# One core of Trainium2, two transformer blocks: transposes ahead of scores in three attentions, two spreads of head roots a few blocks later

**Trace summary.** The page is one execution under the profiler, slowest core; times in us unless marked ns, Lnnn a source line. Parts: engine busy times, 40 slices in busy tenths (PEclk is TensorE's granted clock), DMA queues, the critical chain, the costliest instruction groups (busy, mean ns, idle before and its releaser), DMA issues. The chain is left out here.

```text
span 1874.9 us, 24767 instructions
## 1 busy us (share of the span) xinstructions
PE 1863.6 (99%) x8868; PEld 1495.6 (80%) x8868; DVE 1066.4 (57%) x1742; ACT 742.3 (40%) x1248; POOL 60.0 (3%) x104
## 2 busy tenths in 40 slices
PE   9999999999999999999999999999999999999999
PEld 7777778888888888888888888656777888888887
DVE  6677556756766666733334457766785673333332
ACT  5455445433232233422323334446655352322221
POOL 0001000001111100000000010100000000000000
PEclk9999999999999999999999999999999999999999
DMA  5221223447767563332332332211112333233332
GB/s 185 80 64 59 68 68 113 127 143 219 231 222 225 181 217 107 96 101 93 98 99 92 112 101 90 80 57 46 57 50 75 91 100 96 95 101 91 100 111 91
DMA packets 57853, 207.71 MB, mean 111 GB/s; under 512 B 6640, under 2 KB 6768, under 8 KB 57776
## 3 DMA queue, kind: packets, MB, share of 16 engines
q1 hardware_dynamic: 46800, 167.67, 28.6%
q0 software_dynamic: 10976, 39.00, 6.6%
HBM read 204.48 MB, written 2.10 MB: 110 GB/s over the span
## 5 line engine op out<-in xcount | busy, mean ns | idle before, releaser
L1682 DVE TENSOR_TENSOR LO<-RAW,HI 128x1024 fp32r<-128x1024 f32 x310 | 379.1, 1223 | 401.3 <-ACT HI L1200 399.5
L489 PE MATMUL PS<-XH,HI 128*128 128x512 f32 x1432 | 565.3, 395 | 0.1
L491 PE MATMUL PS<-XH,LO 128*128 128x512 f32 x1432 | 558.2, 390 | 0.0
L490 PE MATMUL PS<-XL,HI 128*128 128x512 f32 x1432 | 557.8, 390 | 0.0
L1200 ACT ACTIVATE HI<-RAW 128x1024 fp32r<-128x1024 f32 x310 | 327.7, 1059 | 524.1 <-PE PS L491 507.9
L489 PEld LDWEIGHTS PS<-XH,HI 128*128 128x128 f32 x1432 | 268.9, 188 | 62.5 <-issue 7.8
L491 PEld LDWEIGHTS PS<-XH,LO 128*128 128x128 f32 x1432 | 268.8, 188 | 57.0
L490 PEld LDWEIGHTS PS<-XL,HI 128*128 128x128 f32 x1432 | 269.2, 188 | 53.7
L489 PE MATMUL PS<-HIDH,HI 128*128 128x512 f32 x528 | 205.5, 389 | 0.0
L491 PE MATMUL PS<-HIDH,LO 128*128 128x512 f32 x528 | 205.5, 389 | 0.0
L490 PE MATMUL PS<-HIDL,HI 128*128 128x512 f32 x528 | 205.5, 389 | 0.0
(11 more groups left out here) (414 smaller groups left out, 2119.1 us busy)
## 6 DMA issues: line engine op xcount, KB each, us to landing
RAW<-weights SPq DMA_DIRECT2D x311, 512.0 KB, 3.5
ADA<-ada POOLq DMA_DIRECT2D x72, 512.0 KB, 4.7
X<-x_in SPq DMA_DIRECT2D x4, 512.0 KB, 6.7
y_out<-X SPq DMA_DIRECT2D x8, 256.0 KB, 4.6
COND<-condition POOLq DMA_DIRECT2D x1, 512.0 KB, 4.5
SQC<-squares SPq DMA_DIRECT2D x1, 320.0 KB, 9.3
TAB_P<-positions POOLq DMA_DIRECT2D x1, 256.0 KB, 5.0
POS<-positions POOLq DMA_DIRECT2D x1, 256.0 KB, 3.7
```

Of the source, the lines that this page charges most:

```text
L489: mm(bank, a, moving[0][:, t, :], start=start, stop=False)
L490: mm(bank, a, moving[1][:, t, :], start=False, stop=False)
L491: ins = mm(bank, z, moving[0][:, t, :], start=False, stop=stop)
L1682: V.tensor_tensor(LO[n0 % 3][:], RAW[n0 % 3][:], HI[n0 % 3][:].bitcast(F32), ALU.subtract)\
```

**Timings so far.**

| | us |
|---|---|
| runs, median of 3 | 1885.13 |
| lowest, highest | 1881.28, 1886.20 |
| profiled execution | 1876.59 |
| its span | 1874.9 |
| TensorE busy in it | 1863.6 |
| VectorE, ScalarE busy | 1066.4, 742.3 |

**Computes.**

```python
z = h @ w_in
fq = rms_norm(fq.reshape(B, S, FOX_HEADS, HEAD_DIM), fox_qk_g[0])
fk = rms_norm(fk.reshape(B, S, FOX_HEADS, HEAD_DIM), fox_qk_g[1])
ya = fox_attention(fq, fk, fv, log_f).reshape(B, S, FOX_WIDTH)
dq = partial_rope(rms_norm(dq..., dsa_qk_g[0]), cos_a, sin_a)
...
yb = dsa_attention(dq, dk, dv, iq, ik, iw, top_k)
merged = jax.nn.sigmoid(ga) * (ya @ w_br_fox) + jax.nn.sigmoid(gb) * (yb @ w_br_dsa)
```

**Modification.** In all three later attentions TensorE does the transposes of step t-1 before the scores of step t, and ScalarE the copies of the transposes before the exponentials. VectorE's order in the attentions is as it was. In the second projection the spread of group 0 moves from step 9, block 6 to step 10, block 2, with VectorE's four products (from the end of step 9 to step 10, ahead of the rotation). The second half of group 2's spread and its two products move from step 18 to step 19. Group 1's spread and the first half of group 2's are written in another way and stay in steps 13 and 17.

```diff
-                    if j - 1 in GROUP_STEPS:
-                        g = GROUP_STEPS.index(j - 1)
-                        amid[6] = lambda g=g: spread_rows(g, range(4) if g < 2 else range(2))
-                    if j == GROUP_STEPS[2] + 2:
+                    if j == GROUP_STEPS[0] + 2:
+                        amid[2] = lambda: spread_rows(0, range(4))
+                    if j == GROUP_STEPS[1] + 1:
+                        amid[6] = lambda: spread_rows(1, range(4))
+                    if j == GROUP_STEPS[2] + 1:
+                        amid[6] = lambda: spread_rows(2, range(2))
+                    if j == GROUP_STEPS[2] + 3:
                         amid[2] = lambda: spread_rows(2, range(2, 4))
...
                 for t in range(NPAIR):
+                    if t >= 1:
+                        pair_turn(a, t - 1)
                     if a != 3 or t:
                         pair_scores(a, t)
-                    if t >= 1:
-                        pair_turn(a, t - 1)
...
+                    if 1 <= t < NPAIR + 1:
+                        n = keys(a, t - 1)
+                        for r in range(2):
+                            act.wait_ge(sem("pt"), AFTER[a] + 2 * t - 1 + r)
+                            if r == 0 and STEPS[a] + t >= 3:
+
+                                act.wait_ge(sem("pair_pv"), STEPS[a] + t - 2)
+                            A(at_["PT"][2 * ((t - 1) % 2) + r][:, 0:n], PS[:, 3 + r, 0:n], ACT.Copy).then_inc(sem("pt_copied"), 1)
                     if t < NPAIR:
                         n = keys(a, t)
                         for u in (2 * t, 2 * t + 1):
...
-                    if 1 <= t < NPAIR + 1:
-                        n = keys(a, t - 1)
...
-                    if j == GROUP_STEPS[2] + 2:
+                    if j == GROUP_STEPS[0] + 2:
+                        for c in range(4):
+                            norm_chunk(0, c)
+                    if j == GROUP_STEPS[2] + 3:
                         norm_chunk(2, 2)
                         norm_chunk(2, 3)
...
-                    if j - 1 in GROUP_STEPS:
+                    if j - 1 in GROUP_STEPS[1:]:
                         g = GROUP_STEPS.index(j - 1)
                         for c in range(4 if g < 2 else 2):
                             norm_chunk(g, c)
```

**After the run.** Run time stayed within half a per cent, up by 0.28%.

The changed kernel takes 1886.06 us (median of 20 runs, 1884.04 to 1892.02), the kernel before, run beside it, 1882.84 us (20 runs, 1876.77 to 1886.20). The ratio is 1.0028, with a 95% interval of 1.0017 to 1.0039: slower by 5.3 us (3.2 to 7.3). The forecast was 1892.4 us, a ratio of 1.0039 to the 1885.13 us known then, within 1885 to 1898. The profiled execution took 1885.97 us; its span is 1884.0 us, 9.1 us longer than before. The median lies 6.3 us under the forecast one; only 2.3 us of that is the starting value (1885.13 as the median of three runs, 1882.84 as that of 20), and the rest is taken up under "The sum".

The account below looks back on a forecast made before the run. TensorE, busy 1863.6 of 1874.9 us, was taken as the bound. Second projection -3.1, attention 2 +8.5, attention 1 0, attention 3 +0.8, edges +1.1 make +7.3 us on the 1885.1 median: 1892.4 us, range 1885 to 1898.

Parts of the forecast that it names:

- Group 0's spread: Second projection: the later spread removes a 2.05 us wait, 0.5 us returns at group 1; gain 1.55 us (0.8 to 2.1).
- Group 2's second half: Second projection: one step later, the 1.43 us wait for VectorE's products goes; gain 1.5 us, zero if last sums come late.
- Attention 2: Transposes would wait for weighed tiles in ten steps, 1.17 us in step 14; 8.5 us lost in all.
- The likeliest case: Whole kernel: the forecast itself, slower by 7.3 us (band +5.7 to +9.5); chance 0.54.
- Rival 1: Attentions: half the loss absorbed, costing 3 to 8.7 us with edges instead of 10.4; net 0 to +5.6 us; chance 0.24.
- rival 2: Attentions: ScalarE's own queue held up the weighing, so the waits vanish; -2.0 us, 1883.1; chance 0.12.
- ScalarE's copies: Attentions: copies ahead of exponentials delay them up to 0.6 us in odd steps, hidden by VectorE's selection round and split.
- rival 3: Attentions 2, 3: exponentials lose 0.5 us in 8 odd steps; group 0's gain also lost; +12.9 us, 1898.0; chance 0.08.
- Attentions 1 and 3: Attention 1 loses nothing; attention 3 loses its deepest shortfall, 0.8 us at step 5 (0.3 to 2.5).
- The edges: Attentions: switching between kinds of matmul costs 0 to 0.05 us in each of 45 steps; 1.1 us taken (0 to 2.3).
- Rival 4: Attention 2: short waits lower the granted clock, half the attention at 1.2 GHz costing some 21 us; about 1913; chance 0.02.
- The sum: Whole kernel: all terms together +7.3 us, profiled execution 1883.9, median 1892.4 us, slower by 0.39%.

Follow-up runs that it names:

- Experiment 3: The changed kernel with both selection rounds of each attention 2 step behind the reciprocals instead of one ahead of them: 1875.88 us, ratio 0.9972 to the kernel before.
- experiment 4: The changed kernel with ScalarE's old order (exponentials, then copies of the transposes) and TensorE's new order: 1885.41 us, ratio 1.0027 to the kernel before.
- experiment 6: The changed kernel with TensorE's old order (scores, then transposes) in the later attentions, ScalarE's new order kept: 1875.02 us, ratio 0.9965 to the kernel before.
- Experiment 5: The changed kernel with the old order of TensorE and ScalarE in attention 2 alone: 1875.85 us, ratio 0.9969 to the kernel before.
- experiment 8: The kernel before with both later spreads, and attention 2's selection rounds both behind the reciprocals, old order in all attentions: 1874.16 us, ratio 0.9955 to before.

**Why the prediction was right.**

**What bounds the kernel.** Right: TensorE does, and each microsecond of wait made or removed appeared in the stages.

**Group 0's spread.** Right in mechanism, and a little too dear. The forecast had the split at 1178.8, the products at 1180.0, group 1's reciprocal ending at 1198.2, and 0.5 us of wait coming back. In the changed trace the same point of the program lies 1.78 us later (1.60 of that stands there since before attention 1); so the split was due at 1180.58 and ran at 1180.37, and the reciprocal was due at 1199.98 and ended at 1199.72. TensorE was due at 1199.48, and could have started at 1199.49. The reciprocal was worked out 0.26 us too late, and the returned wait is 0.29 us (0.22 on the list), not 0.5.

**Group 2's second half.** Right: the 1.43 us are gone, no index sum is late, and attention 2 still waits 0.5 us for the last relu. Together -3.4 against -3.1.

**Attention 2.** The likeliest case held, down to the steps that lose: 0, 1, 2, 3, 6, 7, 10, 11, 14 and 15, and none of the others. Rival 1 had the attentions with their edges at 3 to 8.7 us; by the stages they cost 10.9. Experiment 3 shows the cause by taking it away, and experiments 4 and 6 exclude ScalarE's queue (rival 2). Mis-sized is the sum, 9.7 instead of 8.5 us. Step 14 shows where from. Forecast were 0.99 us of wait for the first tile and 0.17 for the second. Measured: from the last gate matmul's start to the first transpose 1.28 us, which is 1.05 more than the usual 0.23; 0.12 us more than the usual 0.11 in front of the second tile's first transpose; and, unforeseen, 0.17 in place of 0.11 us from each tile's first transpose to the next one, 0.12 us in all. That makes 1.29, and the step lost 1.26. So the waits themselves were read rightly, and what was left out is that a restart costs something beside its wait. The same reading of all ten steps gives 8.7 us of new wait (forecast 8.5) and about 1.0 us of restarts: 0.11 us in eight steps, half of it in step 0, nothing new in step 15, where TensorE had waited before too. Single steps were off by -0.05 to +0.21 us.

**ScalarE's copies.** Right that they hide: 0.4 us of gain in the new order, nothing lost in the old one. The 0.5 us in each of eight odd steps of rival 3 are excluded by experiments 4 and 6.

**Attentions 1 and 3.** Attention 1 has no wait, as said. Attention 3 lost 1.0 us by its sixth step and nothing behind it, the shape of a deepest shortfall and not of a sum; forecast 0.8 at step 5. Its waits are too short for the list. That VectorE's lateness in front of step 5 is the cause is read from the trace; no run takes it away. Experiment 5 shows only that attention 2 isn't.

**The edges.** Too dear: 1.1 us forecast, 0 to 2.3 as bounds. The steps of attention 2 without a wait differ from before by -0.04 to +0.02 us, and all of attention 1 by 0.26. The gate's first matmul starts 0.03 us after the second mask matmul; before it started 0.03 us after the last transpose (step 14: 0.029 us), and not the 0.11 that the prediction set against it, so there was nothing to lose at this edge. The 0.20 us from a transpose to 64-row scores, taken from the first attention's values, is what the changed trace has (0.203 us from the last transpose's start to the first score's). About 0.3 us would have been right.

**Clock.** Rival 4 fell: with its ten steps of short waits, attention 2 had a granted clock of 1.00. The prediction left the clock out of the second projection, and there it may have mattered the other way (the counts above).

**The sum.** 7.3 forecast, 7.5 by stages, 7.3 by the lowest runs and 7.6 by the runs at equal clock. That it is so close is luck in part: the errors (+1.2 in attention 2, +0.2 in attention 3, -0.3 in the projection, -0.8 or so in the edges) nearly cancel. The medians differ by 3.2 us and the ratio says 5.3 (3.2 to 7.3). Taken alone, the ratio lies in rival 1's band (0 to +5.6) and just under the 5.7 us that the prediction called the least that can be told from no change; it is the stages that speak for the forecast. The forecast carried the difference of one profiled execution, whose before had no half-clock stretch (clock 1.000), over to a median, and the runs of before lie higher above their lowest (6.1 us) than those of the changed kernel (2.0 us). With the 2.3 us by which three runs had the median of before too high, that is the whole distance between 1892.4 and 1886.06.

**What to carry to other kernels.**

When an engine has no idle time, a new order on it can't win in that stretch; look up what the old order covered, and compare for each step the end of the supplying chain with the start of the work that asks for it. Where the asker is moved forward, find what stands in front of the supply on its own engine and isn't part of it: here one selection round ahead of two reciprocals, and moving that round gave back attention 2's 9.7 us (0.5 of them by a wait that the old order had too). Compare runs at the same granted clock where the medians of two kernels can hold different shares of it. Split a change with two places into its halves before judging it: here one gained 3.3 us and the other lost 10.9.

**What the runs showed of the hardware.**

**Half-clock stretches in the middle of dense work.** In some executions the granted clock fell to 0.5, which is 1.2 GHz, for 3.41, 6.83 or 10.24 us. Of the ten profiles, seven have one of 3.41 us and one has 6.83 us near 111 to 113 us; three of these also have one of 10.24 us near 755 us, and the order alone one of 3.41 us near 1248; before and the spreads alone have none. The stretch near 755 us, first with the half clock (kernel of experiment 8), then without (spreads alone):

```profile
755.20:765.40 10.20, 10.20 (x36) 8.77 (x35) 3.26 (x10) 2.46 (x6) 0.11 (x1) 0.50 0.18 41
```

```profile
755.20:765.40 10.20, 10.20 (x56) 8.70 (x56) 5.74 (x11) 3.95 (x8) 0.00 (x0) 1.00 0.19 61
```

TensorE shows no idle time in either. A stretch costs a little less than half its length: from start to start against before, the one near 112 us took 1.5 to 1.6 us where it was 3.41 us long and 3.1 where it was 6.83, and the one of 10.24 us took 4.8.

At the first two places the program is the same in all ten profiles, with a fall of the clock or without. Near 755 us it had not waited since 740 us, but the last 2.2 us were matmuls of a single column (kernel of experiment 8):

```profile
752.52 0.95 PE L573 MATMUL PS<-SQC,RB 128*128 128x1 f32 x8
753.33 1.03 PE L578 MATMUL PS<-SQC,T 128*128 128x1 f32 x8
754.22 0.58 PE L515 MATMUL PS<-SQC,RB 128*128 128x1 f32 x4
```

Near 112 us there was a short wait and then single columns again (changed kernel), and near 1248 us, in the order alone, the wait for group 2's products:

```profile
109.59 1.95 PE L860 MATMUL PS<-SQC,LSQ 128*128 128x1 f32 x16 [0.40 <-ACT LSQ L1406]
```

```profile
1245.40 1.13 PE L716 MATMUL PS<-RB,FROM_ROWS 32*128 32x512 f32 x4 [1.44 <-DVE KF L1982]
```

This last wait is one that the new spreads remove, and the only profile with a stretch behind it is of a kernel that still has it; before has it too, and its profile shows no fall. The Trainium skill (TensorE: Matmul & The Clock Gate, HAM oscillation — how this bites in real kernels) ties a fall of the clock to TensorE standing idle; near 755 us the trace doesn't agree, as TensorE waited for nothing there. What starts the stretches, and why only in some executions, stays open. The practical side is that a difference of two profiled spans must be cleared of them before it is read: here 1.5 of 9.1 us.

**A restart is dearer than its wait.** After a wait for another engine the first 128 x 128 transpose took 0.168 us to the start of the next (step 14), where it takes 0.109 us in a run of them. No list of waits shows it. The same 0.165 us stands in steps 1 and 6 of attention 2, and without a wait (experiment 3, step 14) it is 0.108.
